# Five edits to a hybrid decoder layer on eight cores: order of ScalarE's steps in the ConvFFN, its norms, the meeting of the engines, the order of the first loads, and the softmax's small steps

## The edit

1. FFN, ACT: the order of a pair is now first tap of the gate, gelu of the pair before, first tap of the value.
2. FFN, norms: `tail` of the last block of a window is spread over pairs 1 to 6 of the next one (squares at j = 1 and 2, mean at 3, power at 4, the two halves of the scale at 4 and 5, the store at 6), and the norm of the next window's first block over pairs 16 to 19, with its scale in two halves.
3. Meeting: POOL no longer drains, and four engines are waited for in place of five.
4. Start: the seven constants are issued by ACT ahead of its first norm, SP issues `x1` first and the `x` blocks between chunks of `W_in`, POOL issues the score bias earlier; PE transposes all five first blocks before block 0's matmuls, and DVE's order follows.
5. Mix: `nm` is made by two one-head instructions with one tensor input (`tensor_scalar`) in place of one two-head instruction with two (`scalar_tensor_tensor`); `sd` and the sum `den + es` move from DVE to POOL; ACT's `sink_exp` moves to the end of the slot.

```diff
 def stage_end(nc, s, st, n):
-    nc.gpsimd.drain().then_inc(s.bar, 1)
-    nc.gpsimd.wait_ge(s.bar, 5 * n)
+    nc.gpsimd.wait_ge(s.bar, 4 * n)
...
 def mix_pe
     pe.wait_ge(s.ident_ready, 1)
-    a_tr(0)
-    a_tr(1)
+    for a in range(5):
+        a_tr(a)
...
     ins.then_inc(s.z_mm, 1)
-    for a in range(2, 5):
-        a_tr(a)
 def mix_act
+    act.dma_start(out=t.b_kvu[:], in_=d.b_in[:, 512:1280].partition_broadcast(128)).then_inc(s.d_const, 16)
...
+    act.dma_start(out=t.g_post_mix_bc[:], in_=d.g_post_mix.partition_broadcast(128)).then_inc(s.d_const, 16)
     for a in range(5):
         a_sq(a)
...
             exps(p + 1, 1, (0, 1))
-            sink_exp(p + 1)
         part(1)
         mix_in_pool(p)
         part(2)
+        if p + 1 < NSLOT:
+            sink_exp(p + 1)
 def mix_dve, score(p, half, j)
-        dve.scalar_tensor_tensor(out=t.nm[p % 2][:, h:h + 2], in0=t.mx[p % 2][:, h:h + 2], scalar=-1.0, in1=t.nsink[:, h:h + 2],
-                                 op0=ALU.mult, op1=ALU.min).then_inc(s.scores, 1)
+        dve.tensor_scalar(out=t.nm[p % 2][:, h:h + 1], in0=t.mx[p % 2][:, h:h + 1], scalar1=-1.0, scalar2=t.nsink[:, h:h + 1],
+                          op0=ALU.mult, op1=ALU.min)
+        dve.tensor_scalar(out=t.nm[p % 2][:, h + 1:h + 2], in0=t.mx[p % 2][:, h + 1:h + 2], scalar1=-1.0, scalar2=t.nsink[:, h + 1:h + 2],
+                          op0=ALU.mult, op1=ALU.min).then_inc(s.scores, 1)
 def recip(p)
-        dve.wait_ge(s.probs, 8 * p + 8)
-        dve.wait_ge(s.es, p + 1)
-        step(dve.tensor_tensor(out=t.den[p % 2][:], in0=t.den[p % 2][:], in1=t.es[p % 2][:], op=ALU.add))
+        dve.wait_ge(s.den, p + 1)
         dve.reciprocal(out=t.rd[p % 2][:], in_=t.den[p % 2][:]).then_inc(s.rd, 1)
 def mix_pool, slot p
         f_pow(p)
+        if p + 1 < NSLOT:
+            sink_diff(p + 1)
         if p > 0:
             store(p - 1)
         if norm_after_slot(p) is not None:
             a_pow(norm_after_slot(p))
+        if p + 1 < NSLOT:
+            den_sum(p + 1)
 def mix_sp
-    load_win(0)
-    load_win(1)
...
     load_x(1)
-    for c in range(4, 8):
+    for c in range(4):
         load_win(c)
-    for a in range(2, 5):
-        load_x(a)
...
+    load_x(2)
+    load_win(4)
+    load_win(5)
+    load_x(3)
+    load_win(6)
+    load_win(7)
+    load_x(4)
 def ffn_act
             if j < NJ:
-                first_tap(w, j)
+                first_tap(w, j, 0)
             if j > 0:
                 gelu(w, j - 1)
-            if j == 1 and w > 0:
-                tail_sq(4 * w - 1)
-            if j == 18 and w < LAST:
+            if j < NJ:
+                first_tap(w, j, 1)
+            if j in (1, 2) and w > 0:
+                tail_sq(4 * w - 1, j - 1)
+            if j == 16 and w < LAST:
                 norm_sq(4 * w + 4)
 def ffn_dve
             conv(w, j)
-            if j == 1 and w > 0:
-                tail(4 * w - 1)
-            if j == 18 and w < LAST:
-                norm_scale(4 * w + 4)
+            if j == 3 and w > 0:
+                tail_mean(4 * w - 1)
+            if j in (4, 5) and w > 0:
+                tail_scale(4 * w - 1, j - 4)
+            if j == 17 and w < LAST:
+                norm_mean(4 * w + 4)
+            if j in (18, 19) and w < LAST:
+                norm_scale(4 * w + 4, 512 * (j - 18), 512 * (j - 17))
```

More of the change, by code:

```diff
@@ L224, in build_program @@
         s.d_gpre = sem("d_gpre")
+        s.den = sem("den")
         s.rd = sem("rd")
@@ L1140, in mix_dve @@
     dve.tensor_scalar(out=t.fmq[:], in0=t.fm[:, 0:4], scalar1=0.125, scalar2=None, op0=ALU.mult).then_inc(s.fm, 1)
[L1141 to L1155, removed]
+    for a in range(4):
+        a_mean(a)
+        scale_win(2 * a)
+        a_scale(a)
+        scale_win(2 * a + 1)
+        a_evac(a)
+    a_mean(4)
+    dve.wait_ge(s.d_const, 112)
+    dve.tensor_scalar(out=t.nsink[:], in0=t.sink_bc[:], scalar1=-1.0, scalar2=None, op0=ALU.mult).then_inc(s.fm, 1)
     dve.wait_ge(s.row_tr, 2)
     dve.tensor_copy(out=t.cwb[:].rearrange("p c i -> p i c"), in_=bank(t, PTB)[:, 0:176].rearrange("p (i c) -> p i c", i=4)).then_inc(s.cw_sb, 1)
[L1159 to L1171, removed]
     a_scale(4)
@@ L1274, in g_pow, with sink_diff, den_sum @@
         power(t.stat[4 + p % 2][:, 1:2], t.stat[4 + p % 2][:, 0:1], 1, s.g_rstd)
+    def sink_diff(p):
+        pool.wait_ge(s.scores, 4 * p + 4)
+        if p >= 2:
+            pool.wait_ge(s.es, p - 1)
+        pool.tensor_tensor(out=t.sd[p % 2][:], in0=t.nm[p % 2][:], in1=t.nsink[:], op=ALU.subtract).then_inc(s.sd, 1)
+    def den_sum(p):
+        pool.wait_ge(s.probs, 8 * p + 8)
+        pool.wait_ge(s.es, p + 1)
+        pool.tensor_tensor(out=t.den[p % 2][:], in0=t.den[p % 2][:], in1=t.es[p % 2][:], op=ALU.add).then_inc(s.den, 1)
     def store(p):
@@ L1342, in mix_pool @@
     pool.wait_ge(s.mhalf, 1)
-    for a in range(2):
-        a_pow(a)
-    pool.dma_start(out=t.B[:], in_=d.c_bias.rearrange("p (h k) -> p h k", h=8)).then_inc(s.d_bias, 16)
-    for a in range(2, 5):
+    for a in range(5):
         a_pow(a)
@@ L1356, in mix_pool @@
     a_pow(7)
+    sink_diff(0)
+    den_sum(0)
     a_pow(8)
@@ L1659, in gelu, with tail_sq @@
         act.activation(out=c, in_=c, func=AF.Gelu_apprx_tanh).then_inc(s.gelu, 1)
-    def tail_sq(n):
+    def tail_sq(n, half):
         M = tail_rows(n)
-        if n >= 2:
+        if half == 0 and n >= 2:
             act.wait_ge(s.d_y[n % 2], 16 * (n // 2))
-        else:
+        elif half == 0:
             act.wait_ge(s.d_z[n % 2], z_dmas(NSLOT - 1 - (NSLOT - 1 - n) % 2))
-        for half in range(2):
-            act.wait_ge(s.dn_mm, 2 * n + half + 1)
-            act.activation(out=t.ytmp[n % 2][0:M, half * 512:(half + 1) * 512], in_=bank(t, tail_banks(n)[half])[0:M, :],
-                           func=AF.Square, accum_out=t.ssq2[4 + n % 4][0:M, half:half + 1]).then_inc(s.t_sq, 1)
+        act.wait_ge(s.dn_mm, 2 * n + half + 1)
+        act.activation(out=t.ytmp[n % 2][0:M, half * 512:(half + 1) * 512], in_=bank(t, tail_banks(n)[half])[0:M, :],
+                       func=AF.Square, accum_out=t.ssq2[4 + n % 4][0:M, half:half + 1]).then_inc(s.t_sq, 1)
     for w in range(NWIN):
@@ L1696, in ffn_act @@
             if i < 3:
-                tail_sq(4 * w + i)
-    tail_sq(MINI - 1)
-    tail_sq(MINI)
+                for half in range(2):
+                    tail_sq(4 * w + i, half)
+    for n in (MINI - 1, MINI):
+        for half in range(2):
+            tail_sq(n, half)
 def mini_bank(t, m, hv):
@@ L1856, in ffn_pool @@
                 multiply(w, j - 1)
-            if j == 1 and w > 0:
+            if j == 4 and w > 0:
                 tail_power(4 * w - 1)
+            if j == 6 and w > 0:
                 store(4 * w - 1)
```

82 lines of the change are left out of this document (42 added, 40 removed).

## The program it belongs to

```python
def decoder_layer(x, ...):
    h = rms_norm(x, g_pre_mix)
    q, k, v, u = mixer_projection(h, w_in, b_in)
    attn = window_attention_prompt(q, k, v, sinks, slopes)   # bands of 128 + 128 keys, sink in the softmax
    pool = multiscale_pool(u, 0, w_pool, pool_scale)         # trailing means over 2, 4, 8, 16 positions
    mix = concat(rms_norm(attn), rms_norm(pool)) @ w_o
    x = x + rms_norm(mix, g_post_mix)
    up = rms_norm(x, g_pre_ffn) @ w_up                       # 1024 -> 2 * 2816
    c = conv_b + up[0:L] * conv_w[0] + up[1:1+L] * conv_w[1] + up[2:2+L] * conv_w[2]
    a = gelu(c[..., :2816]) * c[..., 2816:]
    return x + rms_norm(a @ w_down, g_post_ffn)

# in the attention, per head and row:
m = max(max(s), sink);  p = exp(s - m);  w = p / (sum(p) + exp(sink - m))
```

## Baseline

| what | value |
|---|---|
| time, median of 3 runs | 1607.95 us (1605.8 to 1608.91) |
| the profiled execution | 1606.55 us, span of its slowest core (core 2) 1605.5 us |
| spans of the eight cores (0 to 7) | 1603.3, 1594.2, 1605.5, 1585.0, 1597.2, 1601.4, 1602.0, 1594.1 us |
| busy share of core 2 | PE 89%, DVE 63%, ACT 49%, POOL 32% |
| chain that ended last | PE 42%, DVE 18%, "issue" 15%, ACT 13%, POOL 7% |
| data | 123.39 MB through the DMA queues, HBM 99 GB/s over the span |

### Profiler output for the unedited kernel

One profiled execution on the slowest core, in us unless ns is written; L12 is line 12 of the kernel. 1 busy time (PEld: TensorE's weight loads), 2 busy tenths in 40 slices (PEclk: granted clock), 3 DMA queues, 4 the chain that ended last, 5 costly groups with the idle time before them and its releaser, 6 DMA issues.

```text
span 1605.5 us, 27723 instructions; the slowest of 8 cores (1585.0 to 1605.5 us)
## 1 busy us (share of the span) xinstructions
PE 1431.0 (89%) x8546; PEld 706.3 (44%) x8546; DVE 1006.2 (63%) x1861; ACT 788.4 (49%) x1795; POOL 513.0 (32%) x553
## 2 busy tenths in 40 slices
PE   3468988788889766999999999999999999999998
PEld 2234545444444432444444444444444444444453
DVE  3367676677777743764764754755755765755771
ACT  1347666677677542543543543543543543543531
POOL 1144333254444422332332332332332332332321
PEclk9779999899899877999999999999999999999999
DMA  7598342466763456953023022022022022024004
GB/s 224 163 218 211 70 103 48 138 132 119 151 107 61 62 88 122 183 100 67 1 46 61 1 53 53 1 52 54 1 53 53 1 53 53 1 44 57 1 2 66
DMA packets 46496, 123.39 MB, mean 77 GB/s; under 512 B 13601, under 2 KB 23039, under 8 KB 46032
## 3 DMA queue, kind: packets, MB, share of 16 engines
q0 software_dynamic: 21584, 53.84, 22.6%
q1 hardware_dynamic: 24548, 67.68, 14.3%
q10 hardware_dynamic: 220, 0.09, 0.0%
HBM read 104.99 MB, written 54.24 MB: 99 GB/s over the span
## 4 chain that ended last, share of the span: by engine, by line
PE 42%; DVE 18%; issue 15%; ACT 13%; POOL 7%; DMA 2%; SPq 1%; POOLq 1%; DVEq 1%; ACTq 0%
PE ps L1584 19%; PE ps L1568 8%; DVE cc L1732 7%; ACT cc L1652 6%; POOL a_sb L1844 6%; PE ps L612 4%; DVE mx L982 4%; PE ps L513 3%; ACT cc L1659 2%; PE ps L562 2%; DVE z L1051 1%; ACT z L837 1%; DMA g_post_mix_bc<-g_post_mix 1%; ACT xb L768 1%; DVE xT L959 1%
## 5 line engine op out<-in xcount | busy, mean ns | idle before, releaser
L1732 DVE SCALAR_TENSOR_TENSOR cc<-ps,cwb,cc 128x510 f32<-128x510 f32 x704 | 480.4, 744 | 193.9 <-ACT cc L1652 193.8
L1568 PE MATMUL ps<-xT,W_up 128*128 128x512 bf16 x2176 | 483.6, 380 | 27.5 <-DVE cc L1732 26.4
L1652 ACT ACTIVATE cc<-ps,cwb 128x510 f32<-128x510 f32 x352 | 256.6, 773 | 365.4 <-POOL a_sb L1844 244.6
L1844 POOL TENSOR_TENSOR a_sb<-cc,cc 128x510 bf16<-128x510 f32 x176 | 225.7, 1283 | 444.8 <-ACT cc L1659 416.5
L1568 PEld LDWEIGHTS ps<-xT,W_up 128*128 128x128 bf16 x2176 | 206.9, 98 | 301.8 <-issue 68.9
L1584 PE MATMUL ps<-W_dn,a_sb 128*128 128x512 bf16 (+1 forms) x1408 | 308.6, 379 | 0.0
L1584 PEld LDWEIGHTS ps<-W_dn,a_sb 128*128 128x128 bf16 (+1 forms) x1408 | 149.6, 107 | 146.5 <-issue 1.5
L1262 POOL TENSOR_TENSOR stat<-stat,mhalf 128x1 f32<-128x1 f32 (+1 forms) x103 | 69.7, 677 | 340.7 <-DVE stat L411 340.2
L798 ACT ACTIVATE P<-ps,nm 128x256 bf16<-128x256 f32 (+2 forms) x264 | 119.6, 463 | 97.8 <-DVE nm L984 67.7
L513 PE MATMUL ps<-xT,W_in 128*128 128x512 bf16 x576 | 152.5, 414 | 0.9 <-DVE xT L959 0.9
L1568 PE MATMUL ps<-xT,W_in 128*128 128x512 bf16 x640 | 141.8, 379 | 1.0 <-DVE cc L1732 1.0
(11 more groups left out here) (204 smaller groups left out, 1458.9 us busy)
## 6 DMA issues: line engine op xcount, KB each, us to landing
y_prompt<-z POOLq DMA_DIRECT2D x56, 512.0 KB, 5.8
x<-xp SPq DMA_DIRECT2D x32, 512.0 KB, 5.9
x_in<-y_prompt SPq DMA_DIRECT2D x28, 512.0 KB, 3.9
W_up<-w_up POOLq DMA_DIRECT2D x16, 384.0 KB, 7.3
W_dn<-w_down POOLq DMA_DIRECT2D x2, 2816.0 KB, 60.7
W_up<-w_in SPq DMA_DIRECT2D x8, 640.0 KB, 6.6
W_up<-w_o SPq DMA_DIRECT2D x8, 512.0 KB, 5.4
y_prompt<-z POOLq DMA_DIRECT2D x8, 504.0 KB, 5.5
```

Source lines behind the costliest of these rows:

```text
L1568: ins = pe.matmul(out=bank(t, bk), lhsT=up_weights(t, hv, j, c), rhs=t.x1nT[:, c, :], start=(c == 0), stop=(c == 7))
L1652: act.activation(out=t.cc[k % 2][hv][:, 0:WOUT], in_=bank(t, GV[k % 2][hv])[:, 2:512], func=AF.Identity, bias=t.cwb[:, ch, 3:4], scale=t.c ...
L1732: dve.scalar_tensor_tensor(out=c, in0=bank(t, GV[k % 2][hv])[:, i:i + WOUT], scalar=t.cwb[:, hv * NJ + j, i:i + 1], in1=c, op0=ALU.mult, o ...
L1844: pool.tensor_tensor(out=t.a_sb[:, j, 0:WOUT], in0=c[0][:, 0:WOUT], in1=c[1][:, 0:WOUT], op=ALU.mult).then_inc(s.a_mul, 1)
```

## Timing with the edit

Run time went down by 3.1%.

The changed kernel takes 1556.72 us (median of 4 runs, 1554.9 to 1557.59), 0.969 of the kernel before (95% interval 0.9666 to 0.9714). The profiled execution took 1554.9 us; its spans by core are 1553.7, 1550.3, 1541.1, 1547.3, 1545.2, 1553.8, 1552.1 and 1547.9 us. The forecast was 1559 us, its range 1544 to 1580. The total came out close, but two of its four terms did not, and they missed in opposite directions.

A forecast was written before the change was run, and what follows sets the result against it. PE was taken to bound the FFN almost fully, with a pair's loop 0.07 us slower; POOL's drain and held `nm` cost time elsewhere. Terms -24 - 10 - 13 + 0 = -47 from 1606.55 gave 1559 us, range 1544 to 1580.

The forecast's parts named there:

- FFN, -24: FFN: reordered ACT and spread norms make PE the bound at 3.46 us a pair, saving 24 us (ends 12 and 27).
- (d): FFN: pairs stay at 3.53 us by PE's own pace, only the spread norms' 15 us come, total 1568; chance 12%.
- (e): FFN: new loop of gelu, value's tap and two DVE steps exceeds its worked 2.91 us; slower, 1622 at 3.75; chance 3%.
- 1.5 for the order and 2.2 for the spreading: FFN, us per window: gelu before the value's tap wins 1.5; spreading tail and norm over several pairs wins 2.2.
- Meeting, -10: Meeting: without POOL's drain, `W_dn` is issued and lands 7.48 us earlier on core 0; slowest core gains some 10 us.
- Rival (b): Meeting: `W_dn` lands no earlier, since eight cores share the memory; gain 2.2 us in place of 10, total 1567; chance 10%.
- Mix, -13: Mix: 19 us from unheld `nm` less 6 for POOL's sums, doubled instructions and returned `sd` cancelling; ends 4 and 23.
- term of 19 for `nm`: Mix: one-input `nm` is no longer held beside POOL's window sums, gaining 19 us, taken between 9.5 and 23.4.
- charge of 6 for POOL's sums: Mix: sum of `den` on POOL delays its window sums, costing 0.9 us in one slot of four, 6 us in all.
- Start, 0: Start: 12.9 us constants wait goes, block 0's matmuls cost 9.0 and delayed loads 6.7; +2.8, taken as 0 (-8 to +7).
- rival (c): Start: loses 8 us, as the constants and block 0 stand in series; total 1567; chance 12%.
- Rival (a): Mix: one-input instructions are held after all, so `nm`'s 19 us vanish; total about 1572, 1580 with both halves held; chance 8%.

## Review

### Why the prediction was right, and where it was not

- **FFN, -24:** by the stages -3.9 in each of windows 1 to 6 and -3.1 in window 7, 26.5 us. PE is the bound, at 3.45 us a pair, as worked out, so rivals (d) and (e), of a pair that stays at 3.53 or of a longer second loop, did not come. The split of 1.5 for the order and 2.2 for the spreading depends on which goes first: 2.4 for the spreading and then 1.5 for the order, or 0.4 for the order and then 3.5 for the spreading. Tail and norm were charged as work set between two pairs; that is so for the norm, whose whole scale takes 2.22 us beside a product of POOL and not 1.5, but what the tail cost was POOL's store ahead of a product.
- **Meeting, -10:** the step that failed is "its issue moves earlier by just that core's drain, 7.48, and the landing with it". The issue did move, by 7.9 us in the mean, but in the changed kernel the landing followed by 3.4. The stretch from the mix's end through window 0's `down` fell by 4.0 us (132.0 to 128.0), the FFN's gain in that window among it, and the drain's own share of that is 2.2; alone on the kernel before, the edit gave 5.6. PE's wait, forecast at 3 us or less, is 10.56 on core 0. Rival (b), with its 2.2, was nearer in size, but `W_dn` does land earlier, and what held it was the copies beside it: with them moved it lands 22 us earlier on core 0, while all eight cores still load it.
- **Mix, -13:** measured -16.7 in the mean, for other reasons. The term of 19 for `nm` was too large: an estimate of what the holds cost in the path is the net 2.4 and 132 x 0.07 = 9 for the doubled instructions, 12 us, of which the 2.4 is within the scatter. So `nm` with its doubling, put at 19 - 10 = 9 net, brought 2.4. `sd`, put at 11, gives 17.9 and carries the stage. The charge of 6 for POOL's sums did not come: `dd` waits 1.2 us in all for them, and the slots that take 14.1 us take as long with the sum of `den` back on DVE. Undone one at a time the three come to 21.9 us, together they gave 16.7; the difference is about what the scatter of three runs can make. That -13 lies near -16.7 is in part luck: the errors of `nm` and of `sd` cancel.
- **Start, 0:** -1.4 in the mean, within the scatter, and nothing in the total when undone, so rival (c) falls. The wait for the constants went, and block 0's matmuls took its place, as the sum had it: PE's first projection starts at 54.0 us in the mean over the cores, for 53.4 before.
- **Rival (a)** falls: no `nm` with one tensor input is held, in 264. The rule of the Trainium skill, page SBUF — State Buffer, section Who interferes with whom, that `tensor_scalar` can contend with GpSimd when its operands meet the conditions of a mode with two ports, does not show at one column, where the longest takes 216 ns; the rule of the same section that an instruction with two SBUF inputs contends with a GpSimd one that reads SBUF does, by the 1.45 us above.
- The terms come to -26.5 - 4.0 - 16.7 - 1.4 = -48.6 in the mean over cores; the mean span fell by 48.9 and the longest by 51.7. The forecast of -47 was close in part by luck: a meeting some 6 us too generous met a mix and an FFN that were too careful.

### What to carry to other kernels

A transfer that is late next is only partly moved by an earlier issue: list what else the DMA engines carry in that stretch, and move what nobody waits for out of it. A small instruction that needs the one right ahead of it costs its wait besides its time, and where both stand in front of a norm that others wait for, it costs that in every slot, which was more here than the longer holds of `nm`. A store in an in-order queue costs what stands behind it, so it goes some steps behind its producer. A gain ahead of a late landing turns into a wait for it: that happened twice here, at the meeting and in slot 4.

### What had not been expected

That taking away holds of over 1 us brings next to nothing net, as the doubled instructions cost nearly as much, and that a step of 0.17 us with its wait is worth 17.9 us in 33 slots. And that the store of a slot lands after 25.9 us between 121 and 147 us, where the median for such stores is 5.4 us over the kernel: moving a load of 1 MB away from there took slot 4 from 21.7 to 16.9 us.
